# GpSimd issues a second set of accumulating transfers ahead of the SSD masks, and VectorE takes two steps of the layer norm earlier

## The chip, the core and the metric

The kernel runs on one core of a Trainium2 chip. The metric is the device time of one execution in microseconds (us); below it is the median of the runs shown. The engines: TensorE (PE, matmuls into PSUM banks), VectorE (DVE), ScalarE (ACT), GpSimd (POOL), and SyncE (SP), which issues transfers. Each takes its own instructions in order; they wait for one another by semaphores. DMA engines move the data.

## The reference, cut to what matters

Two transformer-like blocks over 512 tokens of 1024 features. The change touches work of two stages: the state-space mixer of the first block (`ssd_scan`), and the gated MLP of the second.

```python
def ssd_scan(x, dt, A, Bm, Cm):            # first block, chunks of tokens
    a_cum = jnp.cumsum(a, axis=-1)
    seg = a_cum[..., :, None] - a_cum[..., None, :]
    decay_in = jnp.exp(jnp.where(tril, seg, -jnp.inf))
    cb = jnp.einsum('bclgn,bcsgn->bcgls', Cc, Bc)
    y_diag = jnp.einsum('bcgls,bcgrls,bcsgrp->bclgrp', cb, decay_in, X)
    ...

def second_block(x, p, ...):
    h = rmsnorm_2(x, norm_mix_g[i])
    z = jnp.einsum('bsd,dc->bsc', h, w_in[i])
    uv = jax.nn.gelu(z[..., :o1])
    z_u, z_v = uv[..., :GMLP_WIDTH], uv[..., GMLP_WIDTH:]
    ...
    a = gmlp_spatial_gating(z_u, z_v, ...)   # z_u * (W_s layernorm(z_v) + b_s)
    b = forgetting_attention(q, k, v, ...)
```

## The kernel before

**Matmuls.** Everything is float32, held as a high and a low part, so each product is three matmuls (high by high, high by low, low by high). The weights stream through three slots as strips of 1 MB: SyncE loads a strip into `w_raw`, ScalarE makes `w_hi`, VectorE `w_lo`, and TensorE waits for both. SyncE loads strip s once TensorE has finished strip s - 3. TensorE works off the stages in a written order: `xbc`, `qk`, `z` with the SSD woven in, `v`, `wo_ssd` with the first attention woven in, and so on; in the second block `zv`, then `u` and `qk2b`.

**Seven products instead of eight.** `u` and `qk2b` are done in quarters by seven products each (`linear` on TensorE, i = 0 to 6), with sums of weights ahead and sums of results behind. Some of the weight sums are made in device memory, in the tensor `pre`, before they are needed: SyncE copies a quarter into `pre` (L741, along with strips 5 to 12; four copies for f = 2, then four for f = 3), and GpSimd adds another quarter by an accumulating transfer (`linear_sums`, L809, four transfers of 1 MB for each f). The third waits until the first two have landed, the fourth until the third has. The set for f = 2 is issued ahead of the SSD masks, the one for f = 3 behind them (L891, `linear_sums(1)`). What they make is read only in the second block, at about 815 us.

**SSD.** `z` has 32 pieces of three matmuls, laid between the steps of the four chunks. Per chunk ScalarE loads four tiles `seg_in` (three buffers, the load of tile n + 3 is issued once tile n's mask is made), GpSimd masks each into `decay` (L821), ScalarE takes exponentials (L1928), VectorE multiplies two quarters at a time by a PSUM bank (L2723), and TensorE multiplies by `x_dt` (L943). In the first chunk TensorE runs ten pieces of `z` ahead of the first L943 and two more ahead of the second.

**v and the first attention.** After the masks GpSimd clears half of the staging buffers (L888, once the first strip of `v` is done) and stages the first head (L841). VectorE stages its part of it (L2515) and then scales `z_tok` (L2780) and the values (L2498); TensorE turns `z_tok` (L1332) and computes scores (L1170). ScalarE empties the last bank of `z` by L1818, which TensorE needs for `v`.

**The linear stage.** VectorE's order is written out by hand (L2999 to L3125 and on). `split_low(s)` makes `w_lo` of a staged strip. `linear_diff` reads banks 6 and 7 after product 2, which product 4 writes next; `linear_11` and `linear_22` read the banks of products 3 and 4, and product 6 writes the bank that `linear_22` has read, as `linear_bank` shows:

```python
if i in (3, 5):
    pe.wait_ge(u_snapped, snaps + (0 if i == 3 else 2) + h + 1)
elif i in (4, 6):
    pe.wait_ge(dve_evac, e0 + (0 if i == 4 else 4) + h + 1)
```

The reciprocal of the layer norm's root (L3074) and the shifts (L3092, eight small operations on banks 4 and 5) are steps of the spatial gating, whose first matmuls (L1508) come behind product 0 of `qk2b`. They wait for `ln_ready` (the scaled `zv_tok`) and `shift_ready`.

Of the kernel before, what the change touches and what calls it, by code (L numbers as in the profile page):

```python
# [9 lines left out]
ALU = mybir.AluOpType  # L10
# [3 lines left out]
P = 128  # L14
D = 1024
T = 512
KT = D // P
# [95 lines left out]
FIRST = {}  # L113
# [106 lines left out]
def build(nc, d, out):  # L220
    ctx = ExitStack()
    with ctx:
# [5 lines left out]
        def sb(name, shape, dt=F32, at=None):  # L228
            cols = -(-int(np.prod(shape[1:])) // 8) * 8
            off = cursor[0] if at is None else at  # L230
            if at is None:
                cursor[0] += cols
            place[name] = off
            assert base + 4 * (off + cols) <= nc.sbuf_usable_end, (name, off, cols)
            return nc.alloc_sbuf_tensor_at(name, list(shape), dt, offset=base + 4 * off).ap()

        def sem(name):
            return ctx.enter_context(nc.semaphore(name))
# [15 lines left out]
        gains = sb("gains", [P, N_GAINS, KT])  # L254
# [13 lines left out]
        stats = sb("stats", [P, 3, 8])  # L268
# [86 lines left out]
        shift = sb("shift", [P, KT, P], at=work + 11776)  # L355
# [33 lines left out]
        bank = [ctx.enter_context(nc.psum_tensor(f"bank{j}", [P, T], F32)) for j in range(8)]  # L389
# [93 lines left out]
        shift_ready = sem("shift_ready")  # L483
        zv_gelu = sem("zv_gelu")
        ln_step = sem("ln_step")
        ln_sq = sem("ln_sq")
        ln_std = sem("ln_std")
        ln_ready = sem("ln_ready")
        spatial_done = sem("spatial_done")
        mix_read = sem("mix_read")  # L490
        a_ready = sem("a_ready")
        copied, COPIED0 = [sem("copied"), gains_loaded], [16 * 4, 16 * 5]
# [108 lines left out]
        def fold_part(f, part):  # L601
            k, n = part
            return d["parts"][4 * (len(SEVEN) + f) + 2 * n + k]

        def staged_at(s):
            return u_stage[STAGE_OF[STAGED[s]]]
# [14 lines left out]
        def low_ready(s):  # L621
            return strip_split, s + 1
# [167 lines left out]
        def _(pool):  # L790
# [9 lines left out]

            pool.memset(w16, 0.0).then_inc(w16_ready, 1)

            def linear_sums(n):

                f = 2 + n
                for kind, other in enumerate((fold_part(f, (1, 1)), fold_part(f, (0, 1)), pre[0, f], pre[2, f])):
                    if kind >= 2:
                        pool.wait_ge(summed, 16 * (4 * n + kind))
                    pool.dma_start(pre[kind, f], other, accum_op=ALU.add, max_dma_last_dim=8192).then_inc(summed, 16)  # L809

            pool.wait_ge(copied[0], 16 * 4)
            linear_sums(0)

            for c in range(TT):
                for q in range(4):
                    n = 4 * c + q
# [70 lines left out]
                for name in ("k2", "q2"):  # L887
                    pool.memset(stage1[name][parity].bitcast(F32)[r:r + HEAD, :], 0.0)  # L888


            pool.wait_ge(copied[1], 16 * 5)  # L891
            linear_sums(1)

            pool.wait_ge(unit_done, 2 * FIRST["v"] + 2)
            clear_stage1(0)
# [1476 lines left out]
        def _(dve):  # L2372
            v = nc.vector

            def lo(s):
                j = s % W_SLOTS
                dve.wait_ge(hi_split, s)
                v.tensor_tensor(w_lo[j], w_raw[j], w_hi[j].bitcast(F32), ALU.subtract).then_inc(strip_split, 1)  # L2378
# [223 lines left out]
            def split_low(s):  # L2602
                j = s % W_SLOTS
                dve.wait_ge(hi_split, s)
                v.tensor_tensor(w_lo[j], staged_at(s), w_hi[j].bitcast(F32), ALU.subtract).then_inc(strip_split, 1)
# [405 lines left out]
            split_low(FIRST["u"] + 3)  # L3011
            dve.wait_ge(ln_sq, TT)
            v.tensor_scalar(stats[:, 1, 4:8], stats[:, 0, 4:8], 1.0 / D, EPS2, ALU.mult, ALU.add).then_inc(ln_step, 1)

            def two_tiles(b):
                return bank[b][:, :].rearrange("p (e t) -> p e t", e=2)
# [19 lines left out]
            def linear_diff(f):  # L3036

                for h in range(2):
                    linear_ready(f, 2, h)
                    dve.wait_ge(u_snapped, U_SNAPPED0 + 4 * f + h + 1)  # L3040
                    v.tensor_tensor(u_diff[h], u_first[f][:, 2 * h:2 * h + 2, :], two_tiles(6 + h), ALU.subtract).then_inc(dve_evac, 1)

            def linear_seventh(f):
                dve.wait_ge(u_snapped, U_SNAPPED0 + 4 * f + 4)
                v.tensor_tensor(u_seventh, u_seventh, u_first[f], ALU.add).then_inc(u_step, 1)

            def linear_11(f):
                for h in range(2):
                    linear_ready(f, 3, h)
                    times_rstd(f, quad(linear_to[f], 0, 0, h), two_tiles(2 + h), 0, 0, 2).then_inc(dve_evac, 1)  # L3050
# [8 lines left out]
            def linear_21(f):  # L3059
                for h in range(2):  # L3060
                    linear_ready(f, 5, h)
                    v.tensor_tensor(quad(linear_to[f], 1, 0, h), two_tiles(h), u_diff[h], ALU.add).then_inc(dve_evac, 1)
                linear_scale(f, 1, 0, 8)
# [5 lines left out]
                linear_scale(f, 0, 1, 10)  # L3069

            linear_diff(0)
            split_low(FIRST["u"] + 4)
            dve.wait_ge(ln_std, 1)
            v.reciprocal(stats[:, 2, 4:8], stats[:, 2, 0:4]).then_inc(ln_step, 1)  # L3074
            dve.wait_ge(ln_step, 3)
            for t in range(TT):
                zt = zv_tok[:, t * D:(t + 1) * D]
# [3 lines left out]

            linear_seventh(0)
            split_low(FIRST["u"] + 6)
            dve.wait_ge(*low_ready(FIRST["u"] + 6))
            linear_11(0)
            linear_22(0)
            linear_scale(0, 1, 1, 6)
            split_low(FIRST["qk2b"])
            linear_21(0)
            dve.wait_ge(spatial_done, 1)  # L3090
            for g in range(KT):
                v.scalar_tensor_tensor(shift[:, g, :], bank[4 + g // 4][:, (g % 4) * P:(g % 4 + 1) * P], gains[:, 9, g:g + 1],  # L3092
                                       shift[:, g, :], ALU.mult, ALU.add).then_inc(shift_ready, 1)
            lo(FIRST["qk2b"] + 1)
            linear_12(0)

# [345 lines left out]
            n = NORMS["end2"]  # L3442
# [153 lines left out]
```

## Time and profile before

| what | value |
|---|---|
| time, median of 3 runs (lowest, highest) | 1606.43 us (1605.22, 1608.73) |
| the profiled execution | 1606.43 us, its span 1604.5 us |
| busy: TensorE, VectorE, ScalarE, GpSimd | 98%, 72%, 47%, 13% |
| DMA queues q1 (strips) and q0 (GpSimd's transfers) | 32.3%, 12.9% of 16 engines |
| `w_raw` strip of 1 MB, issue to landing | 4.8 us |
| `pre<-in_parts` and `pre<-pre` by GpSimd, issue to landing | 9.4 us, 10.8 us |

How to read it: TensorE is busy nearly all the time, so an engine beside it matters only where TensorE waits for it. A busy row gives a start and a duration; where an engine stood idle before it, a bracket gives that time and who ended it. The "us to landing" of a transfer runs from its issue until its semaphore moves, while the issuing engine goes on.

### The profile page before, as it was taken

The numbers are of one execution on the slowest core, as the hardware profiler recorded it, in microseconds if no ns is written. First come the engines' busy times: TensorE is split into PE (matmuls) and PEld (weight loads), VectorE is DVE, ScalarE is ACT, GpSimd is POOL, SyncE is SP. The second block draws the span as 40 slices with busy tenths as digits, with TensorE's granted clock in tenths as the row PEclk, the third lists the DMA queues.
The fourth block names the chain that finished last, engine by engine and source line by source line (L and its number), as shares of the span: only waits on it lengthen the run. The fifth ranks groups of instructions, "written<-read, shape, count | busy, mean of one in ns | idle before, by whom it ended". The sixth has DMA issues, their size and how long they took to land.

```text
span 1604.5 us, 21774 instructions
## 1 busy us (share of the span) xinstructions
PE 1579.2 (98%) x8763; PEld 1323.8 (83%) x8763; DVE 1150.1 (72%) x1538; ACT 749.7 (47%) x1041; POOL 203.8 (13%) x281
## 2 busy tenths in 40 slices
PE   9998989999999999999999999999999999999998
PEld 7876777788888888877789987899888888888887
DVE  6755778668475766756778768578777866878857
ACT  6523375544252523524676256554354433443544
POOL 0002136200000000004710156000000000000000
PEclk9999999999999999999999999999999999999999
DMA  5495493165656546783134321244448347344221
GB/s 192 158 261 206 126 301 158 53 220 126 237 126 225 142 132 167 211 254 129 53 133 157 132 79 53 105 158 158 158 157 262 105 132 240 100 146 157 105 105 54
DMA packets 38164, 247.65 MB, mean 154 GB/s; under 512 B 5104, under 2 KB 7600, under 8 KB 12080
## 3 DMA queue, kind: packets, MB, share of 16 engines
q1 hardware_dynamic: 27728, 193.76, 32.3%
q0 software_dynamic: 5472, 39.85, 12.9%
q10 hardware_dynamic: 4864, 12.66, 2.2%
q8 instruction: 69, 1.13, 0.3%
q14 instruction: 31, 0.25, 0.0%
HBM read 235.73 MB, written 44.07 MB: 174 GB/s over the span
## 4 chain that ended last, share of the span: by engine, by line
PE 81%; DVE 8%; DMA 3%; issue 3%; ACT 3%; POOL 2%; DVEq 0%; ACTq 0%; POOLq 0%
PE bank L966 15%; PE bank L968 15%; PE bank L967 15%; PE bank L1388 3%; PE bank L1390 3%; PE bank L1389 3%; PE bank L1014 2%; PE bank L1015 2%; PE bank L1016 2%; PE bank L1493 2%; PE bank L1558 2%; PE bank L1557 2%; PE bank L1556 2%; PE bank L1494 2%; PE bank L1495 2%
## 5 line engine op out<-in xcount | busy, mean ns | idle before, releaser
L966 PE MATMUL bank<-a_hi,w_hi 128*128 128x512 f32 x968 | 381.0, 394 | 0.6 <-DVE x L2457 0.6
L968 PE MATMUL bank<-a_hi,w_lo 128*128 128x512 f32 x968 | 377.2, 390 | 0.0
L967 PE MATMUL bank<-a_lo,w_hi 128*128 128x512 f32 x968 | 376.9, 389 | 0.0
L2378 DVE TENSOR_TENSOR w_lo<-w_raw,w_hi 128x2048 fp32r<-128x2048 f32 x82 | 188.3, 2298 | 69.8 <-ACT w_hi L1683 69.6
L1683 ACT ACTIVATE w_hi<-w_raw 128x2048 fp32r<-128x2048 f32 x84 | 160.3, 1908 | 155.1 <-DMA w_raw<-in_strips 129.1
L968 PEld LDWEIGHTS bank<-a_hi,w_lo 128*128 128x128 f32 x968 | 181.7, 188 | 38.5
L966 PEld LDWEIGHTS bank<-a_hi,w_hi 128*128 128x128 f32 x968 | 181.8, 188 | 38.1 <-issue 2.1
L967 PEld LDWEIGHTS bank<-a_lo,w_hi 128*128 128x128 f32 x968 | 181.9, 188 | 35.5
L1388 PE MATMUL bank<-w_hi,t_hi 128*128 128x512 f32 x280 | 109.3, 390 | 0.1
L1390 PE MATMUL bank<-w_hi,t_lo 128*128 128x512 f32 x280 | 109.0, 389 | 0.0
L1389 PE MATMUL bank<-w_lo,t_hi 128*128 128x512 f32 x280 | 108.9, 389 | 0.0
L902 POOL DMA_DIRECT2D a_part<-in_parts x20 | 17.1, 853 | 638.4 <-DMA a_part<-in_parts 394.5
L1014 PE MATMUL bank<-w_hi,a_hi 128*128 128x512 f32 x224 | 92.1, 411 | 2.2 <-ACT z_tok L1818 2.2
L2272 ACT ACTIVATE up_c<-up_pad,conv_w 128x512 f32<-128x512 f32 x44 | 35.8, 816 | 116.1 <-DVE up_pad L2449 116.0
L1015 PE MATMUL bank<-w_lo,a_hi 128*128 128x512 f32 x224 | 88.0, 393 | 0.0
L1016 PE MATMUL bank<-w_hi,a_lo 128*128 128x512 f32 x224 | 87.9, 392 | 0.0
L966 PE MATMUL bank<-b_hi,w_hi 128*128 128x512 f32 x176 | 68.8, 391 | 0.6 <-DVE b_lo L3372 0.4
L967 PE MATMUL bank<-b_lo,w_hi 128*128 128x512 f32 x176 | 68.5, 389 | 0.0
L968 PE MATMUL bank<-b_hi,w_lo 128*128 128x512 f32 x176 | 68.5, 389 | 0.0
L3356 DVE SCALAR_TENSOR_TENSOR up_c<-up_pad,conv_w,up_c 128x512 f32<-128x512 f32 x88 | 65.8, 748 | 1.8 <-ACT up_c L2272 0.3
L2449 DVE TENSOR_TENSOR up_pad<-bank,rstd 128x512 f32<-128x512 f32 x44 | 30.3, 691 | 49.5 <-PE bank L968 49.5
L2816 DVE TENSOR_TENSOR w_lo<-a_part,w_hi 128x2048 fp32r<-128x2048 f32 x25 | 57.2, 2288 | 10.7 <-ACT w_hi L2000 10.7
(446 smaller groups left out, 3445.9 us busy)
## 6 DMA issues: line engine op xcount, KB each, us to landing
w_raw<-in_strips SPq DMA_DIRECT2D x91, 1024.0 KB, 4.8
a_part<-in_parts SPq DMA_DIRECT2D x25, 1024.0 KB, 7.4
a_part<-in_parts POOLq DMA_DIRECT2D x20, 1024.0 KB, 8.6
pre<-in_parts POOLq DMA_DIRECT2D x8, 1024.0 KB, 9.4
pre<-pre POOLq DMA_DIRECT2D x8, 1024.0 KB, 10.8
fold_raw<-pre SPq DMA_DIRECT2D x8, 1024.0 KB, 4.8
fold_raw<-in_parts SPq DMA_DIRECT2D x6, 1024.0 KB, 5.5
spare<-in_parts SPq DMA_DIRECT2D x5, 1024.0 KB, 15.7
```

Source lines behind the costliest of these rows:

```text
L966: mm(ps[:, :], w_hi[slot][:, k, cols], hi[:, k, :], start=(k == 0), stop=False)
L967: mm(ps[:, :], w_hi[slot][:, k, cols], lo[:, k, :], start=False, stop=False)
L968: return mm(ps[:, :], w_lo[slot][:, k, cols], hi[:, k, :], start=False, stop=(k == kt - 1))
L1014: mm(bank[j][:, :], hi[:, q, tok], w_hi4[slot][:, k, :], start=(q == 0), stop=False)
L1015: mm(bank[j][:, :], hi[:, q, tok], w_lo4[slot][:, k, :], start=False, stop=False)
L1016: return mm(bank[j][:, :], lo[:, q, tok], w_hi4[slot][:, k, :], start=False, stop=(q == KT - 1))
L1388: mm(ps[:, :], hi[:, k, tok], w_hi4[slot][:, k, :], start=(first and k == 0), stop=False)
L1389: mm(ps[:, :], hi[:, k, tok], w_lo4[slot][:, k, :], start=False, stop=False)
L1390: last = mm(ps[:, :], lo[:, k, tok], w_hi4[slot][:, k, :], start=False, stop=(end and k == W4 - 1))
L1683: run(w_hi[j], w_raw[j], ACT.Copy).then_inc(hi_split, 1)
L2378: v.tensor_tensor(w_lo[j], w_raw[j], w_hi[j].bitcast(F32), ALU.subtract).then_inc(strip_split, 1)
L3356: v.scalar_tensor_tensor(up_c[q], up_pad[q][:, j:j + T], flat[:, at * (CONV2 + 1) + j:at * (CONV2 + 1) + j + 1], up_c[q], ALU.mult, ALU.ad ...
```

## The change

Four pieces of code change place, and no work is added or taken away. GpSimd's set for f = 3 (with its wait for the copies) now follows the set for f = 2 directly, ahead of the sixteen masks. On VectorE the split of strip 4 of `u` and the layer norm's reciprocal stand ahead of `linear_diff(0)`, and the eight shifts stand ahead of `linear_11(0)`.

```diff
--- before.py
+++ after.py
@@ -800,16 +800,12 @@
 
             pool.memset(w16, 0.0).then_inc(w16_ready, 1)
 
-            def linear_sums(n):
-
-                f = 2 + n
+            for n, f in enumerate((2, 3)):
+                pool.wait_ge(copied[n], 16 * (4, 5)[n])
                 for kind, other in enumerate((fold_part(f, (1, 1)), fold_part(f, (0, 1)), pre[0, f], pre[2, f])):
                     if kind >= 2:
                         pool.wait_ge(summed, 16 * (4 * n + kind))
                     pool.dma_start(pre[kind, f], other, accum_op=ALU.add, max_dma_last_dim=8192).then_inc(summed, 16)
-
-            pool.wait_ge(copied[0], 16 * 4)
-            linear_sums(0)
 
             for c in range(TT):
                 for q in range(4):
@@ -887,9 +883,6 @@
                 for name in ("k2", "q2"):
                     pool.memset(stage1[name][parity].bitcast(F32)[r:r + HEAD, :], 0.0)
 
-
-            pool.wait_ge(copied[1], 16 * 5)
-            linear_sums(1)
 
             pool.wait_ge(unit_done, 2 * FIRST["v"] + 2)
             clear_stage1(0)
@@ -3011,6 +3004,9 @@
             split_low(FIRST["u"] + 3)
             dve.wait_ge(ln_sq, TT)
             v.tensor_scalar(stats[:, 1, 4:8], stats[:, 0, 4:8], 1.0 / D, EPS2, ALU.mult, ALU.add).then_inc(ln_step, 1)
+            split_low(FIRST["u"] + 4)
+            dve.wait_ge(ln_std, 1)
+            v.reciprocal(stats[:, 2, 4:8], stats[:, 2, 0:4]).then_inc(ln_step, 1)
 
             def two_tiles(b):
                 return bank[b][:, :].rearrange("p (e t) -> p e t", e=2)
@@ -3069,9 +3065,6 @@
                 linear_scale(f, 0, 1, 10)
 
             linear_diff(0)
-            split_low(FIRST["u"] + 4)
-            dve.wait_ge(ln_std, 1)
-            v.reciprocal(stats[:, 2, 4:8], stats[:, 2, 0:4]).then_inc(ln_step, 1)
             dve.wait_ge(ln_step, 3)
             for t in range(TT):
                 zt = zv_tok[:, t * D:(t + 1) * D]
@@ -3081,16 +3074,16 @@
 
             linear_seventh(0)
             split_low(FIRST["u"] + 6)
+            dve.wait_ge(spatial_done, 1)
+            for g in range(KT):
+                v.scalar_tensor_tensor(shift[:, g, :], bank[4 + g // 4][:, (g % 4) * P:(g % 4 + 1) * P], gains[:, 9, g:g + 1],
+                                       shift[:, g, :], ALU.mult, ALU.add).then_inc(shift_ready, 1)
             dve.wait_ge(*low_ready(FIRST["u"] + 6))
             linear_11(0)
             linear_22(0)
             linear_scale(0, 1, 1, 6)
             split_low(FIRST["qk2b"])
             linear_21(0)
-            dve.wait_ge(spatial_done, 1)
-            for g in range(KT):
-                v.scalar_tensor_tensor(shift[:, g, :], bank[4 + g // 4][:, (g % 4) * P:(g % 4 + 1) * P], gains[:, 9, g:g + 1],
-                                       shift[:, g, :], ALU.mult, ALU.add).then_inc(shift_ready, 1)
             lo(FIRST["qk2b"] + 1)
             linear_12(0)
 
```

GpSimd's instructions from the first set on, before (`pre` in device memory, `decay` the masked tiles, `k_blk` and `q_blk` the staging buffers of the attention):

```order
L809 DMA pre<-in_parts 128x2048 [waits copied]
L809 DMA pre<-in_parts 128x2048
L809 DMA pre<-pre 128x2048 [waits summed] x2
L821 AFFINE_SELECT decay<-seg_in_126 128x512 [waits seg_loaded0]
...
L821 AFFINE_SELECT decay<-seg_in_126 128x512 [waits seg_loaded0]
L809 DMA pre<-in_parts 128x2048 [waits gains_loaded]
L809 DMA pre<-in_parts 128x2048
L809 DMA pre<-pre 128x2048 [waits summed] x2
L888 MEMSET k_blk_0_147 64x512 [waits unit_done]
```

The same stretch after:

```order
L808 DMA pre<-in_parts 128x2048 [waits copied]
L808 DMA pre<-in_parts 128x2048
L808 DMA pre<-pre 128x2048 [waits summed] x2
L808 DMA pre<-in_parts 128x2048 [waits gains_loaded]
L808 DMA pre<-in_parts 128x2048
L808 DMA pre<-pre 128x2048 [waits summed] x2
L817 AFFINE_SELECT decay<-seg_in_126 128x512 [waits seg_loaded0]
...
L817 AFFINE_SELECT decay<-seg_in_126 128x512 [waits seg_loaded0]
L884 MEMSET k_blk_0_147 64x512 [waits unit_done]
```

The four transfers that wait for `gains_loaded` (the semaphore that `copied[1]` is) and `summed` moved from behind the last mask to ahead of the first.

VectorE at the start of the linear stage, before (`w_lo` a strip's low part, `u_diff` the results of `linear_diff`, `zv_tok` the normed half):

```order
L3013 TENSOR_SCALAR stats<-stats 128x4
L3041 TENSOR_TENSOR u_diff_228<-u_first_225,bank 128x512
L3041 TENSOR_TENSOR u_diff_229<-u_first_225,bank 128x512
L2605 TENSOR_TENSOR w_lo_59<-u_stage_222,w_hi_56 128x2048
L3074 RECIPROCAL stats<-stats 128x4
L3078 TENSOR_SCALAR zv_tok<-zv_tok,stats 128x1024 x2
```

After:

```order
L3006 TENSOR_SCALAR stats<-stats 128x4
L2598 TENSOR_TENSOR w_lo_59<-u_stage_222,w_hi_56 128x2048
L3009 RECIPROCAL stats<-stats 128x4
L3037 TENSOR_TENSOR u_diff_228<-u_first_225,bank 128x512
L3037 TENSOR_TENSOR u_diff_229<-u_first_225,bank 128x512
L3071 TENSOR_SCALAR zv_tok<-zv_tok,stats 128x1024 x2
```

The two products into `u_diff` moved behind a split and the reciprocal.

VectorE some rows on, before (`u_t` the results of `linear_11`, `linear_22` and `linear_21` with their scaling):

```order
L2605 TENSOR_TENSOR w_lo_58<-u_stage_221,w_hi_55 128x2048
L3028 TENSOR_TENSOR u_t<-bank,rstd 128x2x256 x2
L3057 TENSOR_TENSOR u_t<-bank,u_seventh 128x2x256 x2
L3028 TENSOR_TENSOR u_t<-u_t,rstd 128x4x256
L2605 TENSOR_TENSOR w_lo_59<-u_stage_223,w_hi_56 128x2048
L3062 TENSOR_TENSOR u_t<-bank,u_diff_228 128x2x256
L3062 TENSOR_TENSOR u_t<-bank,u_diff_229 128x2x256
L3028 TENSOR_TENSOR u_t<-u_t,rstd 128x4x256
L3092 SCALAR_TENSOR_TENSOR shift<-bank,gains,shift 128x128 x8
L2378 TENSOR_TENSOR w_lo_57<-w_raw_60,w_hi_54 128x2048
```

After:

```order
L2598 TENSOR_TENSOR w_lo_58<-u_stage_221,w_hi_55 128x2048
L3079 SCALAR_TENSOR_TENSOR shift<-bank,gains,shift 128x128 x8
L3024 TENSOR_TENSOR u_t<-bank,rstd 128x2x256 x2
L3053 TENSOR_TENSOR u_t<-bank,u_seventh 128x2x256 x2
L3024 TENSOR_TENSOR u_t<-u_t,rstd 128x4x256
L2598 TENSOR_TENSOR w_lo_59<-u_stage_223,w_hi_56 128x2048
L3058 TENSOR_TENSOR u_t<-bank,u_diff_228 128x2x256
L3058 TENSOR_TENSOR u_t<-bank,u_diff_229 128x2x256
L3024 TENSOR_TENSOR u_t<-u_t,rstd 128x4x256
L2371 TENSOR_TENSOR w_lo_57<-w_raw_60,w_hi_54 128x2048
```

The eight operations on `shift` moved ahead of the results of products 3, 4 and 5.

## Rows read from the trace of the kernel before

**Rows 1.** TensorE's waits over the span: who for whom, us, times, longest.

```profile
PE bank L943 <- DVE decay L2723: 4.2, 2, 2.3
...
PE bank L1014 <- ACT z_tok L1818: 2.2, 1, 2.2
...
PE bank L1170 <- DVE vs L2498: 0.8, 1, 0.8
...
PE bank L1332 <- DVE z_tok L2780: 0.8, 1, 0.8
```

**Rows 2.** GpSimd in order of time: start, us, line, work, idle time before and releaser.

```profile
86.91 1.90 POOL L809 DMA_DIRECT2D pre<-in_parts  x2 [83.58 <-DMA pre<-in_parts]
...
102.05 0.81 POOL L809 DMA_DIRECT2D pre<-pre  x1 [13.24 <-DMA pre<-in_parts]
...
112.82 0.81 POOL L809 DMA_DIRECT2D pre<-pre  x1 [9.96 <-DMA pre<-pre]
...
130.21 0.63 POOL L821 TENSOR_SCALAR_AFFINE_SELECT decay<-seg_in 128x512 f32<-128x512 f32 x1 [16.58 <-DMA seg_in<-cum_kept]
...
188.56 1.65 POOL L809 DMA_DIRECT2D pre<-in_parts  x2
...
216.70 0.81 POOL L809 DMA_DIRECT2D pre<-pre  x1 [10.62 <-DMA pre<-pre]
...
218.61 0.61 POOL L841 TENSOR_SCALAR q_blk<-qk 64x512 fp32r<-64x512 f32 x1
```

**Rows 3.** Transfers issued from 128.3 to 128.4 us: count, us to landing.

```profile
pre<-in_parts SPq DMA_DIRECT2D x1, 9.3
```

**Rows 4.** Transfers issued from 86.8 to 87 us.

```profile
pre<-in_parts POOLq DMA_DIRECT2D x1, 1024.0 KB, 7.7
```

**Rows 5.** Transfers issued by GpSimd from 656 to 668 us.

```profile
pre<-pre POOLq DMA_DIRECT2D x1, 1024.0 KB, 9.4
```

**Rows 6.** TensorE in order of time, 134 to 205 us.

```profile
134.79 0.39 PE L1016 MATMUL bank<-w_hi,a_lo 128*128 128x512 f32 x1
...
142.01 1.10 PE L943 MATMUL bank<-x_dt,decay 128*32 128x64 f32 x64 [2.33 <-DVE decay L2723]
...
204.71 0.79 PE L1014 MATMUL bank<-w_hi,a_hi 128*128 128x512 f32 x1 [2.25 <-ACT z_tok L1818]
```

**Rows 7.** ScalarE in order of time, 139 to 204 us.

```profile
139.43 1.28 ACT L1928 ACTIVATE decay<-decay,sp_nacum 128x128 f32<-128x128 f32 x4 [1.44 <-POOL decay L821]
...
202.17 1.91 ACT L1683 ACTIVATE w_hi<-w_raw 128x2048 fp32r<-128x2048 f32 x1 [7.41 <-DMA w_raw<-in_strips]
...
203.98 0.67 ACT L1818 ACTIVATE z_tok<-bank,rstd_tok 128x512 f32<-128x512 f32 x1
```

**Rows 8.** VectorE in order of time, 140 to 220 us.

```profile
140.74 1.22 DVE L2723 TENSOR_TENSOR decay<-decay,bank 128x1024 f32<-128x1024 f32 x1 [3.80 <-ACT decay L1928]
...
219.32 1.13 DVE L2515 TENSOR_TENSOR q_blk<-qk,q_blk 64x512 fp32r<-64x512 f32 x1 [2.55 <-POOL q_blk L841]
```

**Rows 9.** The loads of `seg_in`, all sixteen, from the view of that tile.

```profile
DMA to landing us min/median/max: 3.3/3.7/7.4
```

**Rows 10.** TensorE in 2 us: busy, matmuls, granted clock, DMA share, GB/s.

```profile
206.00:208.00 2.00, 2.00 (x6) 0.50 0.88 254
```

**Rows 11.** VectorE in the linear stage, in order of time.

```profile
844.07 1.29 DVE L3041 TENSOR_TENSOR u_diff<-u_first,bank 128x512 f32<-128x512 f32 x2
...
847.88 0.17 DVE L3074 RECIPROCAL stats<-stats 128x4 f32<-128x4 f32 x1
...
857.85 1.28 DVE L3057 TENSOR_TENSOR u_t<-bank,u_seventh 128x512 f32<-128x512 f32 x2
...
864.97 2.15 DVE L3092 SCALAR_TENSOR_TENSOR shift<-bank,gains,shift 128x128 f32<-128x128 f32 x8
```

**Rows 12.** TensorE at the start of products 4 and 6 of `u`.

```profile
848.45 0.28 PE L1493 MATMUL bank<-b_lo,w_hi 128*128 128x256 f32 x1
...
859.97 0.28 PE L1493 MATMUL bank<-b_lo,w_hi 128*128 128x256 f32 x1
```


## The prediction

> **What bounds the kernel now.** I read the views in this order. First TensorE's waits over the whole span: the engine is busy for 98% of it, and its longest waits are 4.2 us for `decay` and 2.2 us for the bank that ScalarE's L1818 empties [rows 1]. So the time is TensorE's stream of matmuls, and an edit counts by what it adds to TensorE's idle time or takes from it. Next GpSimd in order of time [rows 2]: its instructions feed both `decay` and the first attention. Then the landings of the transfers into `pre` [rows 3 to 5], since GpSimd is to wait for them earlier, and TensorE, ScalarE and VectorE around those places with the clock behind a gap [rows 6 to 10]. Last came VectorE and TensorE in the linear stage of the second block [rows 11, 12], where TensorE waits for nobody.
>
> **Part 1: the second set of sums ahead of the SSD masks.** Nothing is added: eight accumulating transfers of 1 MB are issued as before, but the last four now stand ahead of the sixteen `decay` masks, and GpSimd takes its instructions in order.
>
> When does the second set start? It needs all four copies of `pre[.., 3]`. SyncE issues the last at 128.3 us, and it lands 9.3 us later [rows 3]: 137.6. Today the first mask runs at 130.21 and the second set only from 188.56 [rows 2].
>
> How long does it hold GpSimd? From first issue to last, 112.82 - 86.91 = 25.9 us in the first set and 216.70 - 188.56 = 28.1 us in the second [rows 2], and 0.8 us for the last issue itself. Both shared the DMA engines with strips and copies; from 138 to 165 there will be almost none of these, as SyncE's next strips wait for TensorE. The first set splits into 102.05 - 86.91 = 15.1 us for the pair and 10.8 us for the third. A transfer beside a single strip landed after 9.4 us [rows 5], the first of the first set, with little beside it, after 7.7 us [rows 4]. With the 9.4 us row the set takes 15.1 + 9.7 + 0.8 = 25.6 us; with 7.7 us and a pair that is 3 us quicker too, 21.1 us; the slow end is 28.9 us. I take 24.9, near the 9.4 us row and a little below it for the missing strip. The first mask then starts at 137.6 + 24.9 = 162.5 us (158.7 to 166.5).
>
> What waits behind it? ScalarE's exponentials of each mask, VectorE's products with the bank, and TensorE's L943. TensorE fills its time with `z` matmuls until 134.79 and has nothing else that it may do [rows 6]. Behind the first mask come 0.63 us of mask, the issue of the next load, two groups of exponentials of 1.28 us and a product of 1.22 us [rows 2, 7, 8]: the first L943 at about 162.5 + 5.2 = 167.7. The second L943 needs the fourth mask, whose load is issued only behind the first mask and takes 3.3 to 3.7 us (shortest and median of sixteen [rows 9]): 0.7 to that issue, 3.4 to its landing, 0.7 for the mask, 0.4 for an issue, 2 x 1.3 for the exponentials of the third and fourth quarter, 1.2 for the product, 9.0 us in all: 171.5. Today it is at 142.01 [rows 6], and the 4.2 us of waiting ahead of it [rows 1] are part of that, so they are replaced and not added to. **Term: +29.5 us** (+25.7 with a first mask at 158.7; +34.5 with one at 166.5 and a restart that is 1 us slower).
>
> TensorE restarts slowly behind a gap: behind the 2.2 us wait that ends at 204.71, its granted clock from 206 to 208 is 0.50, the 1.2 GHz level, with 6 matmuls in 2 us [rows 6, 10]. Today's waits at 137 and 142 are gaps of the same kind, so the longer gap adds nothing here beyond that 1 us in the upper bound.
>
> **Part 2: what the move gives back.** Today the second set runs from 188.56 to 217.5, into the `v` stage. (a) ScalarE stands for a strip until 202.17 [rows 7], which shares the DMA engines with the `pre` transfers; its L1818 at 203.98 then frees TensorE's bank late, 2.2 us of wait, and the lower clock from 204.7 to about 208 costs half of 3.3 us more, 1.6 us [rows 6, 10]. Without the `pre` transfers the strip comes in time: -3.8 us. (b) GpSimd's staging of head 0 at 218.61 stood behind the set, and VectorE waited 2.55 us for it at 219.32 [rows 2, 8], with the scaling of `z_tok` and the values behind that. TensorE's waits for those, 0.8 and 0.8 us [rows 1], go: -1.6 us. What is late next is the matmul stream itself. **Term: -5.4 us** (-3 if another load or engine is late next; -6.5 with one more us of the score waits).
>
> **Part 3: VectorE in the linear stage.** TensorE waits for nothing there today, so nothing is to be had and slack is to be lost. `linear_diff` (two products, 1.29 us) now stands behind the split of strip 4 and the reciprocal. Its first half used to end at 844.7; now it starts at 848.1 and that half ends at 848.7 [rows 11], while TensorE wants the bank at 848.45 [rows 12]: 0.3 to 0.4 us. From there VectorE is 1.3 us later. The eight shifts (2.15 us) now stand ahead of `linear_11` and `linear_22`. The first half of `linear_22` used to end at 857.85 + 0.64 = 858.5 and will end at 858.5 + 1.3 + 2.15 = 861.95 [rows 11]. TensorE wants that bank for product 6 at 859.97 [rows 12]. With 0.1 us from engine to engine the delay grows to 2.1 us in all, the first 0.4 among them. The strips behind it are split about 3.3 us later, which a TensorE that is 2.1 us late just covers. The shifts are wanted by nobody until product 0 of `qk2b` is done, so their being early buys nothing. **Term: +2.1 us** (+0.5 if the exact ends fall better; +3.7 with a restart at the lower clock, 1.6 us as above).
>
> **Sum.** 29.5 - 5.4 + 2.1 = +26.2 us. The profiled execution took 1606.43 us (span 1604.5, 1.9 us around it), which is also the median of the three runs, so the forecast is 1606.4 + 26.2 = 1632.6, say 1632.5 us. The ends: 25.7 - 6.5 + 0.5 = +19.7 gives 1626, and 34.5 - 3 + 3.7 = +35.2 gives 1642.
>
> **Two rules weighed.** GpSimd stands for 13.24 us at its third transfer [rows 2]: the wait is its own, and what is behind it waits too. By the Trainium skill, page "DMA: Bandwidth & Descriptors", section "Anatomy of one DMA — SWDGE (gpsimd) path", a semaphore wait is served by the sequencer that issues the transfer, before it is sent, and the DMA engines only work off their queues; the trace agrees. By the opposite, the move would cost GpSimd's masks nothing, which is the third rival. The same section fits such a transfer with 2.0 us plus its bytes over 436 GB/s, for 1 MB an estimate of 4.4 us; the trace does not agree for these accumulating ones, with 7.7 and 9.4 us. By that fit the total would be an estimate of 1623 us.
>
> **Rivals.**
> 1. *The queue is quick when nothing else moves.* An accumulating transfer alone would take no longer than a plain strip, which the page of the profile gives as 4.8 us. The set would take 3 x 4.8 + 1.4 = 15.8 us, the first mask would come at 153.4, part 1 would be +20.4, the total 1606.4 + 20.4 - 5.4 + 2.1 = 1623.5. For it: the DMA engines are nearly idle then. Against: 7.7 us with little beside it, 9.4 us beside one strip [rows 4, 5].
> 2. *Nothing comes back.* Behind a gap of over 30 us the `v` stage finds another late load, part 2 gives 0, and part 3 its upper end: 29.5 + 1 + 3.7 = +34.2, 1640.6 us. Against: the wait at 202.17 is for a strip that shared the engines [rows 7].
> 3. *The other side: the set doesn't hold the masks.* Then only parts 2 and 3 count: -5.4 + 2.1 = -3.3, 1603.1 us. It decides where the set is over before TensorE runs out of `z` matmuls at 134.8, so it would have to start by about 104 us; but its last copy is issued at 128.3 [rows 3], and GpSimd's waits do hold what is behind them.
>
> **How the numbers follow.** Forecast 80%, rival 1 9%, rival 2 8%, rival 3 3%. The range for 8 in 10 is 1624 to 1641: the forecast's own, down to near rival 1 and up to rival 2. A change within 0.2%, about 3 us, can't be told from none here. Faster by more needs rival 3: 3%. Within it: 1%. Slower: 96%.
>
> **What would show it.** GpSimd's four later `pre` issues between 137 and 162 us and the first mask behind 158; TensorE idle from 134.8 for over 25 us, with the waits named `decay`, then a clock of 0.50 for 3 to 4 us; no wait of L1014 on L1818 in the `v` stage and none for `z_tok`; in the linear stage two new waits of TensorE on VectorE, about 0.4 and 1.7 us. Wrong would be a first mask before 150, matmuls in the gap, or a total under 1624.

## The result and the profile after

The changed kernel took 1632.5 us, the median of 4 runs (1631.7 to 1632.9), against 1607.4 us (1605.2 to 1608.7) of 4 runs of the kernel before: a ratio of 1.0156, 95% interval 1.0139 to 1.0174. 1632.5 was forecast. The profiled execution took 1633.0 us, its span 1631.1, which is 26.6 more than the 1604.5 before; the sum of the prediction was +26.2. That the median meets the forecast to the tenth is luck: the medians lie 25.1 us apart, and the forecast started from 1606.4 and not 1607.4.

The page after, its first part (busy us, share of the span, instructions):

```profile
PE 1580.2 (97%) x8763; PEld 1325.5 (81%) x8763; DVE 1149.6 (70%) x1538; ACT 749.7 (46%) x1041; POOL 203.2 (12%) x281
```

The instruction counts are those of the kernel before and 1631.1 - 1580.2 = 50.9 us of the span are now without a matmul. Who is waited for stands in TensorE's waits of the changed kernel (who for whom, us, times, longest; L936 is L943 of before, L1486 is L1493, L1163 is L1170):

```profile
PE bank L936 <- DVE decay L2716: 32.0, 3, 29.1
...
PE bank L1486 <- DVE u_t L3053: 1.1, 1, 1.1
...
PE bank L1486 <- DVE u_diff L3037: 0.3, 1, 0.3
PE bank L1163 <- DVE vs L2491: 0.3, 1, 0.3
```

Against [rows 1], `decay` went from 4.2 to 32.0 us; the 2.2 us for the bank that ScalarE empties and the 0.8 us for `z_tok` have no row any more, and `vs` went from 0.8 to 0.3; two waits in the linear stage are new. These are the waits that the prediction named. GpSimd in order of time shows the cause (start, us, line, work, idle time before and releaser); it answers to [rows 2]:

```profile
112.97 0.81 POOL L808 DMA_DIRECT2D pre<-pre  x1 [10.34 <-DMA pre<-pre]
137.24 1.64 POOL L808 DMA_DIRECT2D pre<-in_parts  x2 [23.47 <-DMA pre<-in_parts]
150.14 0.81 POOL L808 DMA_DIRECT2D pre<-pre  x1 [11.25 <-DMA pre<-in_parts]
158.07 0.81 POOL L808 DMA_DIRECT2D pre<-pre  x1 [7.13 <-DMA pre<-pre]
158.61 2.09 POOL L817 TENSOR_SCALAR_AFFINE_SELECT decay<-seg_in 128x512 f32<-128x512 f32 x3
167.53 1.93 POOL L817 TENSOR_SCALAR_AFFINE_SELECT decay<-seg_in 128x512 f32<-128x512 f32 x3 [6.82 <-DMA seg_in<-cum_kept]
```

Read it from the brackets: the set starts when the last copy has landed (137.24), the third and fourth transfers wait for landings, and the first masks follow the fourth issue at once (158.61 instead of 130.21), three together because their loads had long been there. The fourth mask (167.53) then waits 6.82 us for its load. TensorE at these places:

```profile
163.76 1.94 PE L936 MATMUL bank<-x_dt,decay 128*32 128x64 f32 x64 [29.15 <-DVE decay L2716]
...
171.15 1.93 PE L936 MATMUL bank<-x_dt,decay 128*32 128x64 f32 x64 [2.60 <-DVE decay L2716]
...
249.04 1.91 PE L1325 MATMUL bank<-ident,z_tok 128*128 128x128 f32 x16
...
873.68 0.36 PE L1486 MATMUL bank<-b_lo,w_hi 128*128 128x256 f32 x1 [0.31 <-DVE u_diff L3037]
...
886.58 0.35 PE L1486 MATMUL bank<-b_lo,w_hi 128*128 128x256 f32 x1 [1.15 <-DVE u_t L3053]
```

The same step of TensorE's stream in both traces gives how late it is by then, and so a ledger of the 26.6 us:

| step of TensorE | before | after | later by |
|---|---|---|---|
| second L943 (L936) of the first chunk | 142.01 | 171.15 | 29.1 |
| first L943 of the second chunk | 156.67 | 186.84 | 30.2 |
| first L943 of the fourth chunk | 191.35 | 221.77 | 30.4 |
| first turning of `z_tok` (L1332, L1325) | 223.66 | 249.04 | 25.4 |
| first matmul of `u` | 823.23 | 847.99 | 24.8 |
| first spatial matmul (L1508, L1501) | 871.49 | 898.16 | 26.7 |

So the masks cost 30.4, the `v` stage and the stages up to `u` gave back 5.6, and the linear stage cost 1.9.

### The profile page after: what moved, and what is told of

Same layout as the page of the kernel before. It is cut to its first block, busy times and chain, and to the rows that moved or that the text cites. A ratio compares the mean times of both kernels' runs of the same rounds, so it can differ in the third digit from the quotient of the medians.

```text
span 1631.1 us, 21774 instructions
## 1 busy us (share of the span) xinstructions
PE 1580.2 (97%) x8763; PEld 1325.5 (81%) x8763; DVE 1149.6 (70%) x1538; ACT 749.7 (46%) x1041; POOL 203.2 (12%) x281
## 4 chain that ended last, share of the span: by engine, by line
PE 79%; DVE 9%; ACT 4%; issue 3%; DMA 2%; POOL 2%; DVEq 0%; ACTq 0%; POOLq 0%; SPq 0%
PE bank L959 15%; PE bank L961 15%; PE bank L960 15%; PE bank L1381 3%; PE bank L1383 3%; PE bank L1382 3%; PE bank L1007 2%; PE bank L1009 2%; PE bank L1008 2%; PE bank L1551 2%; PE bank L1550 2%; PE bank L1549 2%; DMA pre<-in_parts 1%; PE bank L967 1%; PE bank L1486 1%
```

## Experiments

All ran beside the kernel before, whose median in these groups of runs was 1607.7 us (1606.9 in the last). L numbers are those of the kernel that a row is from. Two theories stand against each other at first: A, the prediction's (GpSimd's queue holds the masks; the two engines' parts add), and B, that one of the parts is worth something else and the other made up for it.

**1. GpSimd's part alone** (VectorE's order as before).

```diff
+            for n, f in enumerate((2, 3)):
+                pool.wait_ge(copied[n], 16 * (4, 5)[n])
...
-            pool.wait_ge(copied[1], 16 * 5)
-            linear_sums(1)
```

> Only GpSimd's set for f = 3 moves; VectorE's order is that of before. Theory: the whole cost but the linear stage's, so start of product 0 of `u` 24.8 us later than in the kernel before, as in the changed kernel, no wait in the linear stage, +24.7 us in all. Rival: VectorE's two moves cost nothing in themselves and the linear stage loses time because it starts on other DMA timing; then the two waits of 0.3 and 1.1 us appear here too and the total is that of the changed kernel, +26.6.

Measured: 1629.7 us (1629.3 to 1631.8), ratio 1.0144 (1.0130 to 1.0157). Its waits:

```profile
PE bank L936 <- DVE decay L2716: 31.8, 3, 28.2
```

and none for `u_diff` or `u_t`. Between the medians that is +22.1 us, by the ratio +23.2, by its interval 20.9 to 25.2, which holds the 29.5 - 5.4 = 24.1 of parts 1 and 2; the profiled execution, 1631.8 us, lies at +25.4 against the profiled one before. The size is known to about 2 us, and the wait says whose it is.

**2. VectorE's part alone** (both moves), and **3. and 4.** each of its moves alone. The reciprocal's:

```diff
+            split_low(FIRST["u"] + 4)
+            dve.wait_ge(ln_std, 1)
+            v.reciprocal(...)
...
             linear_diff(0)
-            split_low(FIRST["u"] + 4)
-            dve.wait_ge(ln_std, 1)
-            v.reciprocal(...)
```

The shifts':

```diff
             split_low(FIRST["u"] + 6)
+            dve.wait_ge(spatial_done, 1)
+            for g in range(KT):
+                v.scalar_tensor_tensor(shift[:, g, :], ...)
             dve.wait_ge(*low_ready(FIRST["u"] + 6))
             linear_11(0)
```

> Only VectorE's two moves. Theory: waits of 0.3 us ahead of product 4 and 1.1 us ahead of product 6 of `u`, +1.9 us by the start of product 1 of `qk2b`, and at the end. Rival: without the GpSimd move the stage hides both, +0 us.

> Only the split of strip 4 and the reciprocal move ahead of `linear_diff(0)`. Theory: a wait of 0.3 us of TensorE ahead of product 4 of `u`; `linear_22` is 1.3 us later, its first half ends at about 859.8 instead of 858.5 against product 6 at 860.4, so no second wait: +0.4 us. Rival: the two waits seen together both come from this move: +1.9 us.

> Only the eight shifts move ahead of `linear_11(0)`. Theory: the first half of `linear_22` ends 2.15 us later, at 860.65 against product 6 at 859.97: one wait, +0.8 us; with the +0.4 us of the other move less than the 1.9 us of both, since both use up the same slack of 1.4 us. Rival: this move alone gives the 1.1 us wait and the other is free: +1.5 us or more.

| kernel | median us | ratio (95%) | new waits of TensorE in the stage |
|---|---|---|---|
| both moves | 1610.0 | 1.0017 (1.0008 to 1.0026) | `u_diff` 0.3, `u_t` 1.1 |
| reciprocal | 1608.5 | 1.0007 (0.9999 to 1.0016) | `u_diff` 0.3 |
| shifts | 1609.5 | 1.0010 (1.0001 to 1.0019) | `u_t` 0.5 |

The waits of both moves together:

```profile
PE bank L1014 <- ACT z_tok L1818: 2.7, 1, 2.7
...
PE bank L1493 <- DVE u_t L3060: 1.1, 1, 1.1
```

+2.3 us was measured for both with +2.1 predicted, and +22.1 and +2.3 add to 24.4 with 25.1 for the whole change: the parts add within the 2 us to which the first is known, and B has no more room than that. The waits of the single moves show more: 0.3 and 0.5 us, against 0.3 and 1.1 together. Each move uses up slack that the other also needs, as the prediction's chain of 1.3 and 2.15 us says. The times are too coarse to show this (+0.8 and +1.8 us, against +2.3 for both). None of the three kernels is faster than the one before. The profiled execution of both moves lies 4.8 us above the one before; 2.7 us of that are longer waits at places that no edit touched: `decay` 6.4 us instead of 4.2, and the 2.7 for the bank instead of 2.2.

**5. Why is the fourth mask so late?** The loads of `seg_in` behind the first mask landed after 8 us where 3.4 had been put. Either they share the DMA engines with the fourth accumulating transfer, issued 1.5 us before them, or the loads are slow behind a long pause. In this kernel the fourth transfer of the second set moves 64 KB instead of 1 MB (it leaves out most of that weight sum); nothing else differs from the changed kernel.

```diff
+                    part = slice(0, 128) if f == 3 and kind == 3 else slice(0, 2048)
-                    pool.dma_start(pre[kind, f], other, accum_op=ALU.add, ...)
+                    pool.dma_start(pre[kind, f][:, part], other[:, part], accum_op=ALU.add, ...)
```

> The changed kernel, but the last transfer of the second set moves 64 KB instead of 1 MB (most of one sum of weights is left out). Theory: the loads of `seg_in` behind the first masks took 7.8 to 8.0 us because they shared the DMA engines with that transfer; here they land in 3.1 to 3.7 us, the fourth mask starts about 4 us after the first instead of 9, and the second L936 starts near 168.4 instead of 171.15 (then bound by the matmuls at the lower clock ahead of it), -2.8 us. Rival: the loads are slow because the queue was silent for 30 us; they land in 7.9 us again, 0 us.

Measured: 1630.0 us (one run), its span 3.0 us under the changed kernel's, 2.8 expected. The loads issued behind the first masks, first in the changed kernel (159.5 to 161 us; count, KB each, median us to landing):

```profile
seg_in<-cum_kept ACTq DMA_DIRECT2D x3, 256.0 KB, 7.9
```

and in this one:

```profile
seg_in<-cum_kept ACTq DMA_DIRECT2D x3, 256.0 KB, 3.6
...
163.84 0.64 POOL L818 TENSOR_SCALAR_AFFINE_SELECT decay<-seg_in 128x512 f32<-128x512 f32 x1 [2.35 <-DMA seg_in<-cum_kept]
...
164.56 1.94 PE L937 MATMUL bank<-x_dt,decay 128*32 128x64 f32 x64 [29.78 <-DVE decay L2717]
...
169.28 1.38 PE L937 MATMUL bank<-x_dt,decay 128*32 128x64 f32 x64
```

The loads are quick again and the pause as long as before, so it is the sharing. It has a second effect, in TensorE's windows (busy us, matmuls, granted clock, DMA share, GB/s), of the changed kernel:

```profile
164.00:170.00 6.00, 4.56 (x70) 0.50 0.67 186
...
174.00:176.00 2.00, 2.00 (x5) 0.50 0.00 0
176.00:178.00 2.00, 2.00 (x7) 0.79 0.03 8
```

and of the one with the small transfer:

```profile
164.00:170.00 6.00, 5.44 (x102) 0.51 0.27 70
170.00:172.00 2.00, 2.00 (x52) 1.00 0.00 0
```

TensorE has no second gap here: its second L937 follows at 169.28 (168.4 was expected), and it is back at 2.4 GHz (1.00) from 170. In the changed kernel, with a second gap of 2.6 us, it is at the 1.2 GHz level (0.50) until between 176 and 178. The second chunk starts at 182.52 instead of 186.84, 4.3 us earlier: 1.9 us are the second L937's earlier start, the other 2.4 the clock behind it. So the loads alone gave less than expected and the clock gave more, and that the 3.0 us lie so near the 2.8 expected is in part luck. The span keeps 3.0 of the 4.3: two waits for `w_lo` at 1160 and 1194 us, 1.2 us together, are in this trace and not in the changed kernel's. GpSimd's part alone has such waits too (1.0 us); no run here shows what brings them.

**6. Is the price a matter of how long the set holds GpSimd?** The changed kernel with the fourth transfer behind the last mask: the masks then wait for three issues, not four.

```diff
+            for f, kind in ((2, 0), (2, 1), (2, 2), (2, 3), (3, 0), (3, 1), (3, 2)):
+                linear_sum(f, kind)
             for c in range(TT):
                 ...
+            linear_sum(3, 3)
```

> The changed kernel, but the fourth transfer of the second set goes behind the last mask. Theory: the first mask stands behind three issues only and comes at about 151 instead of 158.6; its loads share the DMA engines with the third transfer and take about 8 us as before, so the second L936 is at about 163.5, 7.6 us earlier; the fourth transfer beside the strip of 190 + 22 us costs under 1 us: 7 us less than the changed kernel, near 1625. Rival: the masks are held by the last landing and not by the last issue: no change at 158.6.

Measured: 1626.2 us (one run), its span 6.9 us under the changed kernel's, 7 expected.

```profile
150.67 0.81 POOL L810 DMA_DIRECT2D pre<-pre  x1 [11.38 <-DMA pre<-in_parts]
151.21 2.09 POOL L822 TENSOR_SCALAR_AFFINE_SELECT decay<-seg_in 128x512 f32<-128x512 f32 x3
...
156.36 1.93 PE L943 MATMUL bank<-x_dt,decay 128*32 128x64 f32 x64 [21.37 <-DVE decay L2723]
163.46 1.10 PE L943 MATMUL bank<-x_dt,decay 128*32 128x64 f32 x64 [2.31 <-DVE decay L2723]
```

The first mask follows the third issue at once, 7.4 us earlier, and TensorE's wait is shorter by 7.8, the span by 6.9: the landing that GpSimd no longer waits for ahead of the masks comes back nearly in full.

This trace also bounds what run 5 says of the clock. The second gap is as long (2.31 us), but TensorE had been granted 2.4 GHz again by then:

```profile
162.00:164.00 2.00, 0.54 (x38) 1.00 0.42 100
164.00:166.00 2.00, 2.00 (x43) 0.67 0.00 0
```

Its second L943 takes 1.10 us, as in the kernel before, and not the 1.93 of the changed kernel; the level falls to 0.50 only behind it. In GpSimd's part alone the level is 1.00 from 166 to 168 and 0.50 again from 170 to 176, with a second gap of 3.18 us. So what the second gap costs differs from trace to trace.

**7. Can the give-back be had without the price?** The prediction says that the second set, where it was, costs the `v` stage 5.4 us. Three other places for it test that, all with VectorE's order as before. First, between the chunks: the first two transfers behind the masks of chunk 2, the third behind those of chunk 3, the fourth behind the last.

```diff
             for c in range(TT):
                 ...
+                for kind in ((), (0, 1), (2,), (3,))[c]:
+                    linear_sum(3, kind)
```

> The kernel before with its VectorE order, but the second set is laid between the masks: transfers one and two behind the masks of the second chunk, the third behind those of the third chunk, the fourth behind the last. Theory: the copies have landed by then and each wait is over when it is reached, so no mask is late, and the give-back of the `v` stage comes whole: waits of L1014 on L1818 and of L1332 gone, -5.7 us against the kernel before, 1601.7. Rival: the transfers slow the loads of `seg_in` and the strip of 190 us, TensorE waits 2 to 4 us for `decay` or the strip: -2 us or less.

Measured: 1605.2 us (1602.0 to 1606.3), ratio 0.9982 (0.9973 to 0.9991). A gain of 2.4 us where 5.7 was expected. The trace is of its fastest execution (1602.0 us, 4.4 under the profiled one before), so it shows why not all came back, but not all that the median lacks. Its waits and the place of the fourth transfer:

```profile
PE bank L1014 <- ACT z_tok L1818: 1.8, 2, 1.4
...
188.43 0.82 POOL L810 DMA_DIRECT2D pre<-pre  x1
...
200.14 1.92 ACT L1683 ACTIVATE w_hi<-w_raw 128x2048 fp32r<-128x2048 f32 x1 [5.53 <-DMA w_raw<-in_strips]
```

The staging is in time, but the transfer issued at 188.43 still shares the DMA engines with the strip of 190, which landed after 10.2 us; ScalarE stood 5.53 us for it instead of 7.41 [rows 7], and TensorE 0.4 us for its bank instead of 2.2. Another strip, issued at 153.7, met the first two transfers and landed after 13.4 us, with a wait of TensorE of 1.4 us at 169.6. So one accumulating transfer beside a strip is enough to make it late.

**8. Behind the first attention**, where GpSimd has nothing to do from 300 to 338 us.

```diff
-            pool.wait_ge(copied[1], 16 * 5)
-            linear_sums(1)
             pool.wait_ge(unit_done, 2 * FIRST["v"] + 2)
             clear_stage1(0)
             attention("1", "qk")
+            pool.wait_ge(copied[1], 16 * 5)
+            linear_sums(1)
```

> The kernel before with its VectorE order; the second set goes behind the first attention, where GpSimd is idle from 305 to 342 us. Theory: the set needs 25 to 29 us and is over when the next transfer wants GpSimd; the strips there have landed in 4.8 us and are not waited for; no transfer of the set runs beside the masks, the strip of 190 us or the staging. So the 3.8 us and 1.6 us of the `v` stage come back whole: no wait of L1014 on L1818, none of L1332, -5.5 us against the kernel before. Rival: with the set so close to the transfers of the next stage it delays the first of them and TensorE loses there what it won: 0 us.

Measured: 1608.1 us (1605.6 to 1610.0), ratio 1.0004 (0.9995 to 1.0013), no change. (The trace is of an execution of 1605.6 us, again at the fast end.) The `v` stage is as forecast: its strip landed after 4.9 us, no wait for a bank, for `z_tok`, and L1332's step at 218.03 instead of 223.66, 5.6 us earlier. But:

```profile
PE bank L967 <- DVE x L2458: 4.3, 1, 4.3
...
299.77 1.71 POOL L809 DMA_DIRECT2D pre<-in_parts  x2 [0.30 <-POOL score L848]
...
315.45 1.92 ACT L1684 ACTIVATE w_hi<-w_raw 128x2048 fp32r<-128x2048 f32 x1 [5.97 <-DMA w_raw<-in_strips]
...
332.85 0.47 PE L967 MATMUL bank<-a_hi,w_hi 128*128 128x512 f32 x1 [4.27 <-DVE x L2458]
```

The strip issued at 304.9 us now landed after 10.5 us (4.8 in the kernel before). ScalarE takes it ahead of the `a_hi` tiles, VectorE, which stands 4.96 us for the first of them, is late with its steps of `x`, and TensorE waits 4.3 us for one of these: most of the gain is lost at the next place. GpSimd's idle time says nothing about who else is on the DMA engines.

**9. In GpSimd's idle time ahead of the second attention**, behind the `future` mask. The counts on the semaphore move with it, and SyncE waits for the set before it restores `x` and before the strip of `u`.

```diff
             pool.affine_select(out=own, in_=own, ...)
+            pool.wait_ge(copied[1], 16 * 5)
+            linear_sums(1)
             attention("2a", "qk2a")
```

> The kernel before, with VectorE's order as it was, and with the second set of weight sums in neither of its two places: GpSimd issues it after the second pair of a_kept additions and the `future` mask, at about 693 us, in its idle time before 721.3 us (28.1 us in the kernel before); SyncE waits for it before it restores x (about 745 us) and before the strip of `u`. Theory (the set costs time only where something that is due shares the DMA engines or GpSimd's queue with it, and the early place at 188 us costs the v stage 5.4 us through the strip of 190 us): decay wait and v stage as in the run with the set behind the first attention up to about 300 us: no wait of the v stage's products for vs or for banks, first product of `wo_att` 5.6 us earlier than before, no new 4.3 us wait at 333 us since nothing is issued at 299.8, and 1601.0 to 1602.5 us. Rival 1 (the place is bad too): the strips issued at 682.8 to 716 us, 4.9 us each alone and 7 to 10 beside an accumulating transfer, come late for the zv products: new waits of TensorE for w_hi or w_lo of 2 to 6 us between 695 and 745 us, 1603.5 to 1608 us. Rival 2 (GpSimd is late for the second attention): the fourth issue comes after 721.3 us, staging of q_blk and k_blk starts late by as much, and the scores wait for it at about 757 us.

Measured: 1602.0 us, the median of 6 runs (1599.7 to 1602.2) beside 1606.9 of 10, ratio 0.9964 (0.9952 to 0.9977): faster than both kernels.

```profile
PE bank L944 <- DVE decay L2724: 5.8, 2, 5.5
...
688.61 1.71 POOL L810 DMA_DIRECT2D pre<-in_parts  x2
713.65 0.81 POOL L810 DMA_DIRECT2D pre<-pre  x1 [23.33 <-DMA pre<-in_parts]
727.09 0.81 POOL L810 DMA_DIRECT2D pre<-pre  x1 [12.63 <-DMA pre<-pre]
727.65 1.61 POOL L842 TENSOR_SCALAR q_blk<-qk 64x512 fp32r<-64x512 f32 x2
...
DMA to landing us min/median/max: 4.7/10.3/12.2
```

The last line is that of the strips issued from 670 to 750 us. Both rivals' conditions came true: the strips are slow (median 10.3 us), and the set takes 38.5 us, so GpSimd stages the second attention from 727.65, about 11 us late (721.29 before, less the 4.7 us by which all is earlier by then). Neither costs TensorE anything: between 660 and 823 us its waits are those of the kernel before, 2.2 us in all. Here the strips and the staging have that much slack. The `decay` wait is 5.8 us, against 4.2 in the profile of before. It differs between traces with untouched masks (6.4 with VectorE's part alone, 6.1 with the shifts alone, 4.6 with the reciprocal alone), and no edit here explains it.

## Why the prediction was right, and which sizes in it were off

**Part 1, the masks: +29.5 predicted, 30.4 found.** The mechanism is as told: the wait is GpSimd's, and the masks stand behind it. The sum came out by luck, because two sizes inside it were off by about as much, in opposite directions:

- *The hold.* 24.9 us was taken for the set, 158.61 - 137.24 = 21.4 us came. That is the lower bound of the prediction. The single transfers show it, each with little beside it: the third of the set, then the fourth, each from issue to landing:

```profile
pre<-pre POOLq DMA_DIRECT2D x1, 1024.0 KB, 7.7
pre<-pre POOLq DMA_DIRECT2D x1, 1024.0 KB, 8.0
```

The row to go by for these two was the 7.7 us of [rows 4], with little beside it, and not the 9.4 us of [rows 5], with a strip: the prediction had noted that the DMA engines would be nearly idle then, and still went by the busier row. The pair was quicker too, 150.14 - 137.24 = 12.9 us instead of 15.1.
- *The fourth mask's load.* 3.4 us was taken, 7.8 to 8.0 came, since the fourth transfer of the set was still under way. [Rows 9] had a load of 7.4 us as the longest of sixteen, which the prediction left aside; run 5 settled it. With it came a longer stretch at the lower clock. The prediction said that the longer gap would add nothing. The second chunk is 1.0 us later than the second L943 was (30.2 against 29.1): that L936 ran at the 1.2 GHz level, 1.93 us instead of 1.10. Where the level was back by then, as in run 6, nothing was added: 14.65 us from there to the second chunk, 14.66 before.

The rest of the account: the set began at 137.24 instead of 137.6 (-0.4), held GpSimd 3.5 us less, the fourth mask came 8.9 us behind the first instead of 4.1 (+4.8), and from there to the second L943 it took 3.6 us instead of 4.9 (-1.3): -0.4 in all, the 29.1 of the table. The lower clock (+1.0) and a wait of 0.27 us in the third chunk make it 30.4.

**Part 2, the give-back: -5.4 predicted, -5.6 found.** The bank that ScalarE empties and `z_tok` have no wait left, and TensorE's granted clock is 1.00 from 226 to 240 us, where the kernel before has a stretch at 0.50 [rows 10]. One slice of it:

```profile
232.00:234.00 2.00, 2.00 (x10) 1.00 0.94 385
```

Runs 7 to 9 show the cause from the other side. With no accumulating transfer beside the strip of 190 us, L1332 comes at 218.03 (run 8) and at 219.59 (run 9, whose `decay` waits are 1.6 us longer), against 223.66. With one left there and two beside an earlier strip (run 7) it comes at 219.3: most is won back there too, and 1.8 us of waits for ScalarE's bank stay. The 0.8 us for `vs` was only shortened to 0.3; the prediction had it gone.

**Part 3, the linear stage: +2.1 predicted, +1.9 found.** The first wait was 0.31 us (0.3 to 0.4 was forecast), the second 1.15 (about 1.7); VectorE's shifts took 2.16 us ahead of L1486's bank as put:

```profile
882.48 2.16 DVE L3079 SCALAR_TENSOR_TENSOR shift<-bank,gains,shift 128x128 f32<-128x128 f32 x8
884.55 1.29 DVE L3024 TENSOR_TENSOR u_t<-bank,rstd 128x512 f32<-128x512 f32 x2
885.74 1.29 DVE L3053 TENSOR_TENSOR u_t<-bank,u_seventh 128x512 f32<-128x512 f32 x2
```

The waits are 1.5 us of the 1.9. The other 0.4 is in how a wait is counted, from the end of the row before it:

```profile
885.15 0.28 PE L1488 MATMUL bank<-a_hi,w_lo 128*128 128x256 f32 x1
```

Where TensorE doesn't wait, the next matmul starts 0.12 us after this start, not 0.28 (859.85 and 859.97 before). Start against start [rows 12], `u` begins 24.8 us later, product 4 25.2 (873.68 and 848.45) and product 6 26.6 (886.58 and 859.97): the two waits cost 0.5 and 1.4 us and make up the 1.9. Which move brings which wait is settled by runs 2 to 4.

**The rivals.** The first (a queue that is quick when alone, 1623.5) was nearer in kind than its 9% says: the queue was quicker, 7.7 us, but far from the 4.8 us of a strip. The second (nothing comes back) and the third (the set doesn't hold the masks) fell at the waits and at GpSimd's order of time.

**The rule of the Trainium skill** (page "DMA: Bandwidth & Descriptors", section "Anatomy of one DMA — SWDGE (gpsimd) path"): that a wait is served by the issuing sequencer, run 6 bears out, as 7.4 us less of waiting ahead of the masks gave 6.9 us less of time. Its fit gives an estimate of 4.4 us for 1 MB, against the 7.7 and 8.0 us here; the total by it, worked out like the first rival's, is an estimate of 1622.3 us and not the 1623 of the prediction.

## What to carry to other kernels

A wait that an engine makes for a transfer delays everything behind it in that engine's order, so a step whose result is needed 700 us later must not stand ahead of one that is needed now. A transfer without a hurry goes where the DMA engines have room and where the loads beside it have slack, which the engine's own idle time doesn't show: of four places tried, two of them idle time of GpSimd, one gained 5 us, one 2, one nothing, and the changed kernel's lost 22 (medians). When sizing a transfer, take the row with the same company on the DMA engines as the new place will have, and ask in turn what the moved transfer does to the small loads that follow it.

## What the runs showed of the hardware

- An accumulating transfer of 1 MB between places in device memory, issued by GpSimd, takes 7.7 to 8.0 us alone, and what shares the DMA engines with one or two of them takes about twice as long: loads of 256 KB 7.9 us instead of 3.6, a strip of 1 MB 10.2 and 10.5 us instead of 4.8.
- 64 KB by the same kind of transfer landed after 3.0 us.
- Behind a gap of 29.8 us TensorE's granted clock was 0.50 from 164.56 to about 170 us and then 1.00, with no second gap (run 5). With a second gap of 2.6 us it was 0.50 from 163.76 until between 176 and 178 (the changed kernel). In run 6 it was 1.00 again by 162, at the second gap, and fell to 0.50 behind it.
